# Expert stage: slots sorted by token count, four small experts with high and low parts side by side

### Which function is being tuned?

```python
def moe_swiglu(x, router, w_gate, w_up, w_down):
    xt = x.reshape(-1, x.shape[-1])                  # 256 x 1024
    logits = (xt @ router).astype(f32)               # 256 x 8
    top_v, top_i = lax.top_k(logits, TOP_K)          # TOP_K = 2
    gates = jax.nn.softmax(top_v, axis=-1)
    combine = jnp.sum(jax.nn.one_hot(top_i, N_EXPERTS, dtype=f32) * gates[..., None], axis=1)
    y = jnp.zeros_like(xt)
    for e in range(N_EXPERTS):                       # gate, up: 1024 x 2816; down: 2816 x 1024
        y = y + combine[:, e:e + 1].astype(xt.dtype) * swiglu(xt, w_gate[e], w_up[e], w_down[e])
    return y.reshape(x.shape)
```

### What does the change do?

The token counts give the experts slots in falling order. The first four slots work as before; the last four hold up to 64 tokens, whose high parts stand in columns 0 to 63 and low parts in columns 64 to 127 of the same stationary tile. Each weight tile then takes two matmuls (its high and its low part) and not three, and a matmul with a 128x64 matrix of ones where i mod 64 = j (pair_sum) adds the halves. The gather makes rows (token by feature) and then transposes them, for all experts. Weights are addressed by an expert number read from memory. The second pass follows if a count is over 128, or the fifth over 64.

```diff
@@ SyncE: loads
+            def slot_id(slot):
+                return sp.value_load(slot_ids[0:1, slot:slot + 1], min_val=0, max_val=NE - 1)
...
-                        load_up(e + 1, count + 1, q + 2 - NC)
+                        if following is None:
+                            sp.wait_ge(route_done, 1)
+                            following = slot_id((count + 1) % NE)
+                        load_up(following, count + 1, q + 2 - NC)
@@ ScalarE
+            def moe_raw_step(e, q):
+                c = q % NC
+                act.wait_ge(gu_used, NC * (e + 1) + q + 1)
+                wait_for_chunks(act, moe_t, moe_buffer_chunks(e, q))
+                copy(raw[:, c % 2, :], ps[3 if c == 0 else c % 2][:, :]).then_inc(moe_raw, 1)
+
+            def moe_silu2_step(e, q):
+                act.wait_ge(moe_t, NC * e + q + 1)
+                wait_for_chunks(act, moe_h, moe_buffer_chunks(e, q))
+                nc.scalar.activation(sg[:, q % NC % 2, 0:P], ps[2][:, 0:P], ACT.Silu).then_inc(moe_silu, 1)
...
+            def take_rows(e):
+                act.wait_ge(rows_pe, e + 1)
+                copy(xg[:, 0:HALF], ps[6][:, :]).then_inc(rows_a, 1)
...
                     if up or q == NC:
-                        moe_hT_step(e, q - 1)
+                        (moe_silu2_step if small[q - 1] else moe_hT_step)(e, q - 1)
+                    if q == NC - 3 and not last:
+                        take_rows(e + 1)
                     if q == NC - 1 and not last:
-                        take_xg(e + 1)
+                        (take_xg2 if next_small else take_xg)(e + 1)
                     if more:
                         moe_hi_up(e, q + 1, 1)
                     if up:
-                        moe_silu_step(e, q)
+                        (moe_raw_step if small[q] else moe_silu_step)(e, q)
@@ VectorE
+            def sort_slots():
...
+                link(v.tensor_tensor(after, rep(key, NE), rep_last(key, NE), ALU.is_gt))
+                link(v.tensor_reduce(pos, after, AX.X, ALU.add))
+                link(v.tensor_tensor(hot, rep(pos, NE), rep_last(iota[:, 0:NE], NE), ALU.is_equal))
...
+                link(v.tensor_tensor(found, every, rep(hot, NE), ALU.mult))
+                link(v.tensor_reduce(slots[:, :].rearrange("p (r a) -> p r a", a=NE), found, AX.X, ALU.add))
+                note(copy(slot_ids[:, :], slots[:, 48:56]))
+                note(copy(worst[:, 0:2], slots[:, 56:58]))
+                note(v.tensor_scalar(worst[:, 2:3], slots[:, 56 + BIG:57 + BIG], float(CAP - SCAP), None, ALU.add))
...
+                link(v.tensor_reduce(cnt, worst, AX.X, ALU.max))
+                copy(overflow[:, :], cnt).then_inc(route_done, 1)
...
+            def moe_hT2_step(e, q):
+                n = NC * e + q + 1
+                b = q % NC % 2
+                hT = hh[:, b, 0:P].rearrange("p (s q) -> p s q", s=2)
+                dve.wait_ge(moe_silu, n)
+                v.tensor_tensor(hh[:, b, 0:P], sg[:, b, 0:P], ps[2][:, P:2 * P], ALU.mult).then_inc(moe_h, 1)
+                dve.wait_ge(dn_used, NC + moe_buffer_chunks(e, q))
+                dve.wait_ge(moe_h, n)
+                copy(hTh[:, b, :, 0:SCAP], hT).then_inc(moe_hTh, 1)
+                dve.wait_ge(moe_hTh, n)
+                low(hTh[:, b, :, SCAP:CAP], hT, hTh[:, b, :, 0:SCAP]).then_inc(moe_hTl, 1)
@@ TensorE
+            def up_products2(dst, x_both, high, slot, need):
+                for h in range(2):
+                    pe.wait_ge(lo_made, need[h])
+                    for k in range(4 * h, 4 * h + 4):
+                        mm(dst, x_both(k), high[h][:, k % 4 * HALF:(k % 4 + 1) * HALF], start=(k == 0), stop=False)
+                        last = mm(dst, x_both(k), gu_lo[slot][:, k * HALF:(k + 1) * HALF], start=False,
+                                  stop=(k == KD - 1))
+                    last.then_inc(gu_used if h else gu_first_used, 1)
...
+            def moe_turn2(e, q):
+                pe.wait_ge(moe_raw, NC * e + (q + 1 - NC * BIG))
+                pe.wait_ge(moe_hTl, NC * e + q)
+                for b in range(4):
+                    last = mm(ps[2][:, b * SCAP:(b + 1) * SCAP], raw[:, q % NC % 2, b * P:(b + 1) * P], pair_sum,
+                              start=True, stop=True)
+                last.then_inc(moe_t, 1)
...
-            def gather(e):
+            def pick_rows(e, small):
                 pe.wait_ge(pick_made, 2 * e + 2)
-                for k in range(KD):
+                for half in range(2):
                     for tt in range(TT):
                         for src in (xh, xl):
-                            last = mm(ps[6 + k // 4][:, (k % 4) * P:(k % 4 + 1) * P],
-                                      src[:, tt, k * P:(k + 1) * P], pick[:, tt, :],
+                            first_slot = SCAP if src is xh else 0
+                            which = pick2[:, tt, first_slot:first_slot + CAP] if small else pick[:, tt, :]
+                            last = mm(ps[6 + half][:, :], which, src[:, tt, half * HALF:(half + 1) * HALF],
                                       start=(tt == 0 and src is xh), stop=(tt == TT - 1 and src is xl))
+                last.then_inc(rows_pe, 1)
+
+            def turn_rows(e):
+                pe.wait_ge(rows_a, e + 1)
+                pe.wait_ge(rows_v, e + 1)
+                for k in range(KD):
+                    last = nc.tensor.transpose(ps[6 + k // 4][:, (k % 4) * P:(k % 4 + 1) * P], xg[:, k * P:(k + 1) * P],
+                                               ident)
                 last.then_inc(gathered, 1)
```

More of the change, by code:

```diff
@@ L50 @@
 CAP = P
+SMALL = NE // 2
+BIG = NE - SMALL
+SCAP = CAP // 2
+NO_RANK = -1e4
+MOVED = 1000.0
 HALF = 512
@@ L176, in build @@
         rank = route[:, 32:48].rearrange("p (a b) -> p a b", b=8)
+        slots = sb("slots", [P, 64])
+        comb_s, mask_s, rank_s = [slots[:, 16 * n:16 * n + 16].rearrange("p (a b) -> p a b", b=8) for n in range(3)]
+        slot_ids = sb("slot_ids", [P, NE], I32)
         cmp_m = route[:, 0:16]
@@ L238, in build @@
         xTl = part("xT_lo", "W", KD * W1_COLS, KD * S)[:, :].rearrange("p (k s) -> p k s", k=KD)
-        hTh = part("hT_hi", "W", 15424, 512)[:, :].rearrange("p (b s q) -> p b s q", b=2, s=2)
-        hTl = part("hT_lo", "W", 15936, 512)[:, :].rearrange("p (b s q) -> p b s q", b=2, s=2)
+        hTh = part("hT_hi", "W", 15488, 512)[:, :].rearrange("p (b s q) -> p b s q", b=2, s=2)
+        hTl = part("hT_lo", "W", 16000, 512)[:, :].rearrange("p (b s q) -> p b s q", b=2, s=2)
         w_cols_lo = part("w_cols_lo", "W", 0, (N_COL - 2) * KD * P)[:, :].rearrange("p (n k c) -> p n k c", k=KD, c=P)
@@ L271, in build @@
         yel = part("ye_lo", "W", 13312, D)
-        pick = part("pick", "W", 14336, 2 * P)[:, :].rearrange("p (a q) -> p a q", a=2)
-        pickT = part("pickT", "W", 14592, 2 * P)[:, :].rearrange("p (a q) -> p a q", a=2)
+        xg = nc.alloc_sbuf_tensor_at("xg_rows", [P, D], F32, offset=starts["W"] + 4 * 12288)
+        pick_area = part("pick", "W", 14336, 2 * (CAP + SCAP))
+        pick = pick_area[:, 0:2 * P].rearrange("p (a q) -> p a q", a=2)
+        pick2 = pick_area[:, :].rearrange("p (a q) -> p a q", a=2)
+        pickT = part("pickT", "W", 14720, 2 * P)[:, :].rearrange("p (a q) -> p a q", a=2)
+        raw = nc.alloc_sbuf_tensor_at("raw", [P, 2 * HALF], F32, offset=starts["W"] + 4 * 11264)[:, :]\
+            .rearrange("p (b n) -> p b n", b=2)
+        perm = W[:, 13312:14336]
         rt = W[:, 10240:11264].rearrange("p (b n) -> p b n", b=4)
@@ L500, in _ @@
             load_up(0, 0, RING + 1)
[L501 to L504, removed]
+            e = expert(0, 0, False, start=RING)
+            for slot in range(1, NE):
+                e = expert(e, slot, slot == NE - 1)
             sp.wait_ge(route_done, 1)
@@ L510, in _ @@
                     load_up(0, NE, q)
-                with sp.Fori(0, NE - 1) as e:
-                    expert(e, e + NE, False)
-                expert(NE - 1, 2 * NE - 1, True)
+                e = 0
+                for slot in range(NE):
+                    e = expert(e, slot + NE, slot == NE - 1)
             for tt in range(TT):
@@ L834, in take_xg, with take_xg2 @@
                         .then_inc(xg_a, 1)
+            def take_xg2(e):
+                act.wait_ge(gathered, e + 1)
+                act.wait_ge(gu_used, NC * (e + 1))
+                copy(xgh[:, 0:4, :], ps[6][:, :].rearrange("p (k q) -> p k q", k=4)).then_inc(xg_a, 2)
             def take_ye(e):
@@ L839, in take_ye, with expert @@
                     copy(yeh[:, half * HALF:(half + 1) * HALF], ps[4 + half][:, :]).then_inc(ye_a, 1)
-            def expert(e, last):
+            def expert(e, own_small, next_small, last=False):
+                small = [own_small] * NC + [next_small] * 2
                 for q in range(2, NC + 2):
@@ L866, in moe_pass @@
                     moe_hi_up(first, 0, 1)
+                take_rows(first)
                 take_xg(first)
@@ L880, in moe_pass @@
```

(146 more changed lines are left out.)

31 lines of the change are left out of this document (25 added, 6 removed).

### What does the profiler show before the change?

The page is one execution under the profiler, slowest core; times in us unless marked ns, Lnnn a source line. Parts: engine busy times, 40 slices in busy tenths (PEclk is TensorE's granted clock), DMA queues, the critical chain, the costliest instruction groups (busy, mean ns, idle before and its releaser), DMA issues.

```text
span 1356.7 us, 16742 instructions
## 1 busy us (share of the span) xinstructions
PE 1269.5 (94%) x6052; PEld 1042.7 (77%) x6052; DVE 964.2 (71%) x1109; ACT 743.2 (55%) x845; POOL 18.1 (1%) x16
## 2 busy tenths in 40 slices
PE   6989989999979887999999999999999999999993
PEld 5978778888767746788788787788787787787782
DVE  4445664444336535878978978978988988988984
ACT  3243334444302504767767767767767667667771
POOL 0000000000001300000000000000000000000000
PEclk9965799999979895999999999999999999999997
DMA  9350044656350321698798788789789779779760
GB/s 360 127 217 1 32 169 193 239 237 240 141 217 24 132 94 50 259 404 323 307 391 336 306 379 347 311 362 361 310 349 376 308 336 390 310 327 395 311 279 33
DMA packets 43935, 348.78 MB, mean 257 GB/s; under 512 B 5264, under 2 KB 11760, under 8 KB 18416
## 3 DMA queue, kind: packets, MB, share of 16 engines
q1 hardware_dynamic: 38592, 334.93, 61.3%
q10 hardware_dynamic: 5296, 13.24, 2.7%
HBM read 347.08 MB, written 1.07 MB: 257 GB/s over the span
## 4 chain that ended last, share of the span: by engine, by line
PE 85%; DVE 8%; ACT 3%; issue 3%; DMA 0%; DVEq 0%; ACTq 0%
PE ps L1442 23%; PE ps L1444 22%; PE ps L1443 22%; PE ps L1423 6%; PE ps L1542 2%; PE ps L1792 2%; PE ps L1516 2%; DVE gu_lo L928 2%; PE ps L1528 1%; PE ps L1774 1%; ACT moe_up_hi L601 1%; DVE W L1351 1%; DVE dn_lo L928 1%; ACT W L643 1%; PE ps L1430 1%
## 5 line engine op out<-in xcount | busy, mean ns | idle before, releaser
L928 DVE TENSOR_TENSOR gu_lo<-gu,moe_up_hi 128x2048 fp32r<-128x2048 f32 x176 | 402.6, 2288 | 70.0 <-ACT moe_up_hi L601 69.1
L601 ACT CAST moe_up_hi<-gu 128x2048 fp32r<-128x2048 f32 x176 | 336.5, 1913 | 0.0
L1442 PE MATMUL ps<-moe_up_hi,xg_hi 128*128 128x512 f32 x704 | 279.6, 397 | 13.0 <-DVE gu_lo L928 10.9
L1444 PE MATMUL ps<-moe_up_hi,xg_lo 128*128 128x512 f32 x704 | 275.6, 391 | 0.0
L1443 PE MATMUL ps<-gu_lo,xg_hi 128*128 128x512 f32 x704 | 275.1, 391 | 0.0
L928 DVE TENSOR_TENSOR dn_lo<-dn,moe_dn_hi 128x2048 fp32r<-128x2048 f32 x88 | 201.1, 2285 | 12.0 <-ACT moe_dn_hi L601 12.0
L601 ACT CAST hT_hi<-ps 128x256 fp32r<-128x256 f32 x110 | 41.0, 372 | 289.4 <-PE ps L1774 199.5
L601 ACT CAST moe_dn_hi<-dn 128x2048 fp32r<-128x2048 f32 x88 | 168.7, 1917 | 19.3 <-PE ps L1444 19.0
L1443 PE MATMUL ps<-dn_lo,hT_hi 128*128 128x512 f32 x440 | 172.1, 391 | 0.0
L1442 PEld LDWEIGHTS ps<-moe_up_hi,xg_hi 128*128 128x128 f32 x704 | 132.6, 188 | 51.3 <-DVE gu_lo L928 21.7
L1444 PEld LDWEIGHTS ps<-moe_up_hi,xg_lo 128*128 128x128 f32 x704 | 132.6, 188 | 28.5
(11 more groups left out here) (232 smaller groups left out, 1663.1 us busy)
## 6 DMA issues: line engine op xcount, KB each, us to landing
gu<-in_l_exp_gate_up SPq DMA_DIRECT2D x88, 2048.0 KB, 11.9
dn<-in_l_exp_down SPq DMA_DIRECT2D x88, 1024.0 KB, 12.0
gu<-in_l_ffn_gate_up SPq DMA_DIRECT2D x11, 2048.0 KB, 9.3
dn<-in_l_ffn_down SPq DMA_DIRECT2D x11, 1024.0 KB, 4.7
W<-in_l_w_out ACTq DMA_DIRECT2D x2, 4096.0 KB, 17.7
W<-in_l_w_in SPq DMA_DIRECT2D x4, 1608.0 KB, 13.0
W<-in_l_w_cols SPq DMA_DIRECT2D x5, 1024.0 KB, 12.8
gu<-in_l_cmpk_w SPq DMA_DIRECT2D x1, 2048.0 KB, 18.1
```

The source lines that it names most:

```text
L601: return nc.scalar.copy(dst, src)
L928: return v.tensor_tensor(dst, src, hi.bitcast(F32), ALU.subtract)
L1442: mm(dst, a_hi, b_hi, start=start, stop=False)
L1444: return mm(dst, a_lo, b_hi, start=False, stop=stop)
```

### What were the times without the change?

| | value |
|---|---|
| median of 3 runs | 1361.49 us (1351.61 to 1362.48) |
| the profiled execution's own time | 1358.55 us |
| its span | 1356.7 us |
| TensorE matmuls busy (PE) | 1269.5 us, 94% |
| VectorE busy (DVE) | 964.2 us, 71% |
| ScalarE busy (ACT) | 743.2 us, 55% |
| DMA, mean over the span | 257 GB/s, 348.78 MB |
| share of the chain that ended last | PE 85%, DVE 8%, ACT 3%, issue 3% |
| low part of a down weight half (dn_lo) on DVE | 88 x 2285 ns |

### What was predicted before the run?

TensorE was taken to set the pace before, VectorE to bound small experts after. From 1361.5 us, 33 us saved in four small experts and about 7 us of costs gave 1336 us, range 1322 to 1354 us.

### What happened to the run time?

Faster: a run takes 2.8% less time than it did.

The changed kernel takes 1321.87 us, median of 4 runs (1313.09 to 1325.24), against 1359.26 us before (now 4 runs, one more than in the table of before, whose median was 1361.49 us): a ratio of 0.9718 (0.9688 to 0.9747), faster by about 37 us. The profiled execution took 1320.82 us, its span is 1319.0 us, 37.7 us less than the 1356.7 us of before.

The account below looks back on a forecast made before the run.

Parts of the forecast that it names:

- The second pass: Expert stage: if the fifth largest expert has over 64 tokens, about eight more periods run, some 2130 us; chance 6%.
- That VectorE, not TensorE, would bound a small expert: Small experts: TensorE falls to some 75 us, but all weights are still split, so the saving ends at VectorE.
- The feared chain of turn, silu, h and low part in every chunk: Milder risk in small experts: this chain stalls every chunk and eats the gain; no chance of its own given.
- The size of a small expert: Period of one small expert in the expert stage: 91 to 94 us, estimated, against 100.7 us before.
- 91 us of VectorE's work: VectorE per expert before: low parts 75.5 us, steps on h 9, additions to y 3, copies some 3.
- The step on h with its three small operations: VectorE in small experts: three dependent small operations, about 0.9 us a chunk instead of 0.83.
- The saving of 33 us: Expert stage: four small experts, each 92.5 us instead of 100.7 us, save 33 us.
- The costs of 7 us: Sort, longer gather, large experts' extra and the first loads' wait for a value read: together about 7 us against the saving.
- the sort of the slots: Some 15 linked VectorE operations that order the slots, perhaps 3 us.
- a dearer gather: Gather with copy, transposes, copy: 2 us more ahead of the first expert, some 0.5 us more in each of four large experts.
- the read of the expert number: Each expert's first load waits for a value read on the queue's engine; loads in flight should cover it.
- The transfers at 80 us per expert: Loads of 34.6 MB per expert at 430 GB/s take 80 us: not binding before VectorE, but little slack.

### Why the direction was right and the size wrong

**The main cause.** With the three-product form TensorE set the pace, busy 99.4 of 100.7 us per expert. In the small slots the two-product form takes a third of the weight products away, and the period falls to 91.0 us on average, where VectorE is busy 86.9 us. With every slot put back to three products, and the sort and the new gather kept, the period stayed at 99.9 us and the stage from the first addition to y to the end took 703.2 us; it takes 707.9 us in the kernel before and 667.5 us in the changed one. So 35.6 of the 40.3 us won there are the two-product form's.

**That VectorE, not TensorE, would bound a small expert: right.** Leaving out one of the two products per weight left the period at 91.1 to 92.1 us, though the granted clock fell to 0.77 in it. Loading a sixth fewer bytes left it at 90.6 to 91.1 us. Halving the low parts of the down weights took 10 us of VectorE's work away and brought the period to 87.7 us, no further: a loop through all engines (low part, products, sum of halves, silu, cast) takes 7.43 us per chunk there, where VectorE took 7.46 us. With that loop cut, by putting the cast ahead of the silu, and VectorE's work untouched, the period fell by only 1.2 us. With both edits together it fell to 86.6 us, and there ScalarE waited 21.9 us over three periods for the down weights to land, against 1.2 us with the half low parts alone: the transfers come next. The feared chain of turn, silu, h and low part in every chunk was real and just short enough.

**The size of a small expert: 91 to 94 us forecast, with 92.5 us in the sum; 91.0 us measured.** The size came out partly by luck, as two errors offset each other: the sum had 91 us of VectorE's work and 1.5 us on top, measured are 86.9 us of work and 4 us in which VectorE waits (2.6 us for casts) or stands between instructions. I had added up durations. Passes of 2.29 us follow each other every 2.20 us, as they overlap, so that 33 of them occupy 72.7 us and not 75.5 us; the engine's busy time in a period was 86.7 us before already, and not the 91 us of the sum. The step on h with its three small operations took 0.86 us, 0.9 us forecast. The splitting of the weights cost VectorE the same passes in both kernels, whatever was taken from the products. The Trainium skill, "VectorE: DVE Perf Modes", section "The perf-mode tier table (the rule you actually need)", has 2293 ns for a float32 tensor_tensor of 2048 elements and no faster mode for it; the trace agrees with 2288 ns.

**The saving of 33 us: 38 us.** Three small periods gave 29.2 us, the last slot 7.3 us, and the large slot that carries the first two chunks of a small one 1.9 us (0.7 us of it from the gather). I had counted four slots of 8.2 us and nothing in the slot ahead of them.

**The costs of 7 us: the step that failed most.** I had added 3 us for the sort of the slots and 4 us for a dearer gather. Measured, these terms took back only about 0.7 us of the 38.4 us that the small slots won (2.6 us more up to the first addition, 1.4 us less in two large periods, 0.5 us less at the end), and 1.7 us of the 2.6 was there before the first changed instruction. The gather was forecast as 2 us dearer at the start and 0.5 us in each large expert. It is cheaper: eight matmuls in 1.8 us and eight transposes in some 1.0 us against 32 matmuls in 3.5 us, since few wide matmuls replace many of 128 columns. The extra copies run on engines with time to spare: VectorE's busy time in a large period rose by 0.8 us, to 87.5 of 100 us. Each large period fell by 0.7 us, and the first gather came out 0.6 us shorter too (the shift of 1.7 us was 1.1 us behind it). The sort is 3.3 us of VectorE, near the 3 us forecast, but the shift grew behind it only from 1.1 to 2.6 us; with the 0.7 us that the next gather gives back, the first expert absorbed about a third of the sort. Together these misses, 5 us in the saving and 6 us in the costs, put the time 14 us under the 1336 us forecast, just below the lower end of the range (1321.87 us against 1322 us); another 2 us come from the median of before, 1361.49 us when I forecast and 1359.26 us with a fourth run.

**The second pass and the read of the expert number.** I had given 6% to a fifth expert with over 64 tokens, which would run the whole stage again. That branch was not taken on these inputs. The queue's read of the expert number, needed ahead of each expert's first load, stays hidden: all waits of the queue that the profile shows over three periods are for TensorE to free a buffer, 238 us in the small slots and 266 us before.

**The transfers at 80 us per expert: not the bound, as forecast, but close.** In a period of 91 us the queues run at 380 GB/s and are busy 0.92 of the time (0.84 before), and in the shortest period measured, 85.3 us with the early cast and half of the down low parts, 0.97. The Trainium skill, "DMA: Bandwidth & Descriptors", section "Measured (HBM→SBUF, 128 partitions, SWDGE, issued from GpSimd)", has 425 GB/s for a load of 16 MB on one core. The trace of before agrees, with plateaus of 430 GB/s under loads of 1 and 2 MB.

### What carries over to other kernels?

When one engine is relieved, take the new floor from the busy time of the next engine in a window of one period, not from a sum of durations: neighbouring instructions overlap, and 33 passes made a difference of 3 us. It is a floor: the measured period was 4 us above the 86.9 us of work. A small floor gained by relieving one engine is soon met by others; here VectorE's 7.46 us per chunk, a loop of 7.43 us and the transfers, by estimate 7.3 us (34.6 MB per expert at 430 GB/s over 11 chunks), lay within some two per cent. Relieving one of them alone brought 3.3 us (VectorE) or 1.2 us (the loop) of a period of 91 us. An extra pass through an engine that has slack, as the rows gather makes, is worth it when it turns many narrow matmuls into few wide ones.

### What did the runs show that was not expected?

Less work for TensorE came with a lower clock: with one product per weight the granted clock in the small slots was 0.76 to 0.78, a mean between its two levels of 1.2 and 2.4 GHz, against 0.98 to 1.00. The period was 91.7 us and not 91.0 us on average, with TensorE busy 67 us of it and VectorE 86.9 us.

The clock of an untouched stage can move a comparison by more than the effect sought. With all slots large the kernel measured 1347.15 us against 1359.77 us. Its profile is 11.6 us shorter than that of before (1345.1 against 1356.7 us), but 7.6 of these 11.6 us arose in layer 0, where TensorE left the 1.2 GHz level some 20 us sooner (granted clock 1.00 in 130 to 140 us, against 0.50 up to 150 us) although the code is the same. The expert stage from the first addition to y on accounts for 4.7 us.
